# Moving three small jobs of a hybrid mixer from VectorE to ScalarE, and reordering scores, variance and a weight's low part

**Trace summary.** One profiled execution on the slowest core, in us unless ns is written; L12 is line 12 of the kernel. 1 busy time (PEld: TensorE's weight loads), 2 busy tenths in 40 slices (PEclk: granted clock), 3 DMA queues, 4 the chain that ended last, 5 costly groups with the idle time before them and its releaser, 6 DMA issues.

```text
span 874.9 us, 14119 instructions
## 1 busy us (share of the span) xinstructions
PE 851.3 (97%) x5418; PEld 760.9 (87%) x5418; DVE 704.7 (81%) x905; ACT 568.7 (65%) x673; POOL 48.1 (5%) x99
## 2 busy tenths in 40 slices
PE   9999899999999999999999999999999999999995
PEld 8987899999999999978987888878788888888783
DVE  6999978655655448999878988888888998888888
ACT  7638886433444337469937777786877777877863
POOL 2001014000000000010102000000000000000031
PEclk9999999999999999999999999999999999999998
DMA  9920238997355547510456999999999999999981
GB/s 354 419 79 2 97 119 328 406 422 281 121 192 197 186 175 286 234 51 1 159 213 234 332 358 418 411 389 379 378 403 346 412 355 389 361 392 374 373 310 71
DMA packets 40009, 240.74 MB, mean 275 GB/s; under 512 B 5033, under 2 KB 5385, under 8 KB 19329
## 3 DMA queue, kind: packets, MB, share of 16 engines
q1 hardware_dynamic: 32864, 209.09, 62.1%
q0 software_dynamic: 5936, 27.19, 8.2%
q10 hardware_dynamic: 1152, 3.69, 1.0%
HBM read 215.01 MB, written 25.51 MB: 275 GB/s over the span
## 4 chain that ended last, share of the span: by engine, by line
PE 84%; DVE 10%; ACT 4%; issue 1%; POOL 0%; DVEq 0%; ACTq 0%; POOLq 0%
PE ps L532 11%; PE ps L533 10%; PE ps L534 10%; PE ps L864 9%; PE ps L866 9%; PE ps L865 9%; PE ps L880 4%; PE ps L878 4%; PE ps L879 4%; DVE low L343 2%; PE ps L573 2%; PE ps L886 1%; PE ps L546 1%; DVE xtok L1960 1%; PE ps L609 1%
## 5 line engine op out<-in xcount | busy, mean ns | idle before, releaser
L1757 DVE TENSOR_TENSOR elow<-raw,whi 128x2048 fp32r<-128x2048 f32 (+1 forms) x126 | 261.7, 2109 | 29.6 <-ACT whi L1250 29.1
L1250 ACT ACTIVATE whi<-raw 128x2048 fp32r<-128x2048 f32 (+1 forms) x144 | 250.1, 1781 | 45.4 <-PE ps L880 19.4
L993 ACT ACTIVATE whi<-raw 128x2048 fp32r<-128x2048 f32 (+1 forms) x58 | 105.7, 1824 | 112.2 <-PE ps L534 112.2
L343 DVE TENSOR_TENSOR low<-raw,whi 128x2048 fp32r<-128x2048 f32 (+2 forms) x66 | 131.6, 1996 | 41.6 <-ACT whi L993 41.6
L532 PE MATMUL ps<-nhi,whi 128*128 128x264 f32 x528 | 151.9, 288 | 3.6 <-DVE Cs L1726 3.1
L533 PE MATMUL ps<-nlo,whi 128*128 128x264 f32 x528 | 150.4, 285 | 0.0
L534 PE MATMUL ps<-nhi,low 128*128 128x264 f32 x528 | 149.8, 284 | 0.0
L864 PE MATMUL ps<-whi,ehi 128*128 128x512 f32 (+1 forms) x384 | 146.6, 382 | 0.8 <-DVE low L1757 0.3
L866 PE MATMUL ps<-whi,elo 128*128 128x512 f32 (+1 forms) x384 | 144.5, 376 | 0.0
L865 PE MATMUL ps<-elow,ehi 128*128 128x512 f32 (+1 forms) x336 | 126.3, 376 | 0.0
L532 PEld LDWEIGHTS ps<-nhi,whi 128*128 128x128 f32 x528 | 99.5, 189 | 4.9 <-DVE Cs L1726 3.5
(11 more groups left out here) (411 smaller groups left out, 1450.4 us busy)
## 6 DMA issues: line engine op xcount, KB each, us to landing
raw<-in_w_experts SPq DMA_DIRECT2D x104, 1024.0 KB, 6.9
raw<-in_w_dense SPq DMA_DIRECT2D x53, 1024.0 KB, 5.4
raw<-in_w_experts SPq DMA_DIRECT2D x32, 768.0 KB, 6.8
xs<-zero POOLq DMA_DIRECT2D x5, 2560.0 KB, 34.2
Cs<-in_state_c POOLq DMA_DIRECT2D x2, 2064.0 KB, 11.0
out_new_s<-Cs POOLq DMA_DIRECT2D x2, 2064.0 KB, 8.7
raw<-in_w_dense SPq DMA_DIRECT2D x8, 512.0 KB, 3.5
raw<-in_w_experts SPq DMA_DIRECT2D x8, 512.0 KB, 6.5
```

Of the source, the lines that this page charges most:

```text
L343: return engine.tensor_tensor(low[:, u % NRAW, part], raw[:, u % NRAW, part], whi[:, u % NHI, part].bitcast(F32), ALU.subtract)
L993: act.activation(whi[:, u % NHI, 0:n], raw[:, u % NRAW, 0:n], ACT.Copy).then_inc(hi_done, 1)
L1250: act.activation(high_slot(odd, c)[:, 0:kt * w], raw[:, c % NRAW, 0:kt * w], ACT.Copy).then_inc(hi_done, 1)
L1757: dve.tensor_tensor(low_slot(it, odd, c)[:, part], raw[:, c % NRAW, part], high_slot(odd, c)[:, part].bitcast(F32), ALU.subtract).then_inc ...
```

**Old kernel.**

| | us |
|---|---|
| three runs: median (lowest to highest) | 875.25 (874.28 to 877.16) |
| the profiled execution: its own time, span | 876.65, 874.9 |
| TensorE busy | 851.3 (97%) |
| TensorE weight loads busy | 760.9 (87%) |
| VectorE busy | 704.7 (81%) |
| ScalarE busy | 568.7 (65%) |
| GpSimd busy | 48.1 (5%) |

**Task.**

```
a   = conv31(xa * sigmoid(ga));  a_out = silu(group_layernorm(a))          # branch A
cb  = silu(conv4(xb)); q, k, v = headwise(...)                             # branch B
s   = (q k^T) * exp(dmat - m_t);  num = s v + w_inter * (q C)
h   = num / max(|den|, exp(-m_t));  hb = head_layernorm(h)
C_new = decay * C + sum(g k v)                                             # per sample: 8 memories
b_out = sigmoid(z) * (hb + skip * cb)
xc  = conv4(xc); h_c = rglru(xc); c_out = h_c * gelu(gc)                   # branch C
y   = concat(a_out, b_out, c_out) @ w_out
```

**Change tried.** The first tap of convolution A and of convolution C is made on ScalarE, and VectorE goes on from tap 1; taps 26 and 27 of A come before the copy of q. The scores wait for the exponents (`R_dve`) instead of their exponentials. ScalarE makes the values of the samples before the gates' square root and the squares of A, and splits values and keys later. TensorE makes the variance of A between two tiles of z's second unit, and its way back after them. The denominators of both token tiles are one operation, and the normed heads of the samples are made by ScalarE. In the tail, one weight's parts come ahead of ScalarE's decay and VectorE's sum of the first memories.

```
-TAPS = (0, 26, 31)
+TAPS = (1, 27, 28, 31)
...
+        shift = gs[:, :]
...
             def mixer_scores(l):
-                pe.wait_ge(S["E_done"], l + 1)
+                pe.wait_ge(S["R_dve"], 3 * (l + 1))
...
             def mixer_numerator(l):
                 pe.wait_ge(S["lna_xm"], l + 1)
-                pe.wait_ge(S["v1_done"], 3 * (l + 1))
-                pe.wait_ge(S["nq_out"], l + 1)
+                pe.wait_ge(S["v1_done"], 3 * l + 2)
                 pe.wait_ge(S["P_done"], l + 1)
                 for h in range(H):
                     ...
+                pe.wait_ge(S["v1_done"], 3 * (l + 1))
+                pe.wait_ge(S["nq_out"], l + 1)
...
             def mixers(l):
                 group(20 * l + 3, nhi, nlo, (0,), (1,))
+                mixer_numerator(l)
+                group(20 * l + 3, nhi, nlo, (1,), (0,))
                 lna_variance(l)
-                mixer_numerator(l)
+                group(20 * l + 3, nhi, nlo, (1,), (1,))
                 lna_back(l)
-                group(20 * l + 3, nhi, nlo, (1,), (0, 1))
...
             # ScalarE, layer(l)
                 last.then_inc(S["diag_b"], 1)
+                act.wait_ge(S["apad_done"], l + 1)
+                for i in range(2):
+                    last = act.activation(ac[:, i, 0:TP], apad[:, i, 0:TP], ACT.Identity, scale=A_(l, 0, i), bias=A_(l, 31, i))
+                last.then_inc(S["diag_b"], 1)
...
                 act.activation(gg[:, :, :], gg[:, :, :], ACT.Gelu_apprx_tanh).then_inc(S["gg_done"], 1)
+                act.wait_ge(free[0], freed(20 * l + 2))
+                act.wait_ge(S["pads"], 8 * l + 3)
+                for i in range(2):
+                    last = act.activation(xcv[:, i, 0:TP], xcp[:, i, 0:TP], ACT.Identity, scale=C_(l, 0, i), bias=C_(l, 4, i))
+                last.then_inc(S["gg_done"], 1)
                 act.preload_act_table(ACT.Exp)
...
-                act.preload_act_table(ACT.Sqrt)
-                act.wait_ge(S["lna_xm"], l + 1)
-                act.activation(sga[:, :, :], ac[:, :, :], ACT.Square).then_inc(S["lna_sq"], 1)
                 # ... v1, both token tiles
-                act.wait_ge(S["rg_dve"], l + 1)
-                act.activation(tmp, tmp, ACT.Sqrt, scale=0.25).then_inc(S["rg_sqrt"], 1)
                 # ... v1, samples
-                # ... vs and ks, high parts
+                act.preload_act_table(ACT.Sqrt)
+                act.wait_ge(S["rg_dve"], l + 1)
+                act.activation(tmp, tmp, ACT.Sqrt, scale=0.25).then_inc(S["rg_sqrt"], 1)
+                act.wait_ge(S["lna_xm"], l + 1)
+                act.activation(sga[:, :, :], ac[:, :, :], ACT.Square).then_inc(S["lna_sq"], 1)
                 # ... lv square roots, lw
+                # ... vs and ks, high parts
...
                 act.activation(hr[:, :, :], hr[:, :, :], ACT.Sqrt, bias=LN_EPS).then_inc(S["sd_done"], 1)
+                act.wait_ge(S["var_done"], 2 * (l + 1))
+                act.wait_ge(S["num_ps"], l + 1)
+                for h in range(H):
+                    last = act.activation(ht[0:NB, 2, h * P:(h + 1) * P], nq[:, h, 0:P], ACT.Identity, scale=hr[0:NB, 2, h:h + 1], bias=shift[:, h:h + 1])
+                last.then_inc(S["h_norm"], 1)
...
                 act.activation(nhi[:, 2:6, :], cb[:, :, :], ACT.Copy).then_inc(S["y_hi"], 1)
+                hi(U + 10)
                 decay(0, (1, 2, 3))
                 spread(1)
-                hi(U + 10)
...
             # VectorE
             def conv_c(l):
-                # ... tap 0 by tensor_scalar, taps 1 to 3, then the samples
+                # ... the samples
+                dve.wait_ge(S["gg_done"], 2 * (l + 1))
+                # ... taps 1 to 3
...
                 conv_c(l).then_inc(S["xcv_done"], 1)
+                conv_a_taps(1)
                 dve.wait_ge(S["q_ps"], l + 1)
...
                 step(dve.scalar_tensor_tensor(ix[:, :, :], ix[:, :, :], 1.0, xcv[:, :, :], ALU.add, ALU.mult))
-                conv_a_taps(1)
+                conv_a_taps(2)
                 dve.wait_ge(S["E_done"], l + 1)
...
-                for j in (2, 0, 1):                     # denominators: three times two operations
+                for den, dst, low_ in dens:             # twice two: samples, both token tiles
                     step(dve.scalar_tensor_tensor(dst, den, -1.0, low_, ALU.mult, ALU.max))
-                    settle()
...
-                for j, (_, n) in enumerate(TILES):
+                dve.scalar_tensor_tensor(shift, mv[0:NB, 2, :, 0], -1.0, hr[0:NB, 2, :], ALU.mult, ALU.mult).then_inc(S["var_done"], 1)
+                for j, (_, n) in enumerate(TILES[0:2]):
                     for h in range(H):
                         last = dve.tensor_scalar(ht[0:n, j, h * P:(h + 1) * P], numerators(j, h)[:, 0:P], ...)
                 last.then_inc(S["h_norm"], 1)
...
+                lo(U + 10)
                 sample_states(0, 4)
-                lo(U + 10)
```

More of the change, by code:

```diff
@@ L388, in build @@
         nq = Cp[0:NB, :, :]
+        shift = gs[:, :]
+        ht = E[:, :, :].rearrange("p h c -> p (h c)").rearrange("p (t c) -> p t c", t=3)
         wt = E[:, :, :].rearrange("p a b -> p (a b)").rearrange("p (j h i) -> p j h i", j=3, h=H)
@@ L593, in conv_b @@
                 pe.wait_ge(free[1], freed(20 * l + 1))
-                pe.wait_ge(S["diag_b"], l + 1)
+                pe.wait_ge(S["diag_b"], 2 * l + 1)
                 for i in range(H):
@@ L722, in mixer_turn_back @@
             def mixer_turn_back(l):
-                pe.wait_ge(S["h_norm"], l + 1)
-                ht = E[:, :, :].rearrange("p a b -> p (a b)").rearrange("p (t c) -> p t c", t=3)
+                pe.wait_ge(S["h_norm"], 2 * (l + 1))
                 for h in range(H):
@@ L1161, in layer @@
                     act.activation(lw[0:n, planes, :, :], lv[0:n, planes, :].rearrange("p j (c o) -> p j c o", o=1).to_broadcast([n, m, 4, 64]), ACT.Copy).then_inc(S["lna_wide"], 1)
+                act.wait_ge(S["R_ps"], l + 1)
+                act.wait_ge(S["v1_done"], 3 * (l + 1))
+                act.activation(vs[0:NB, :, P + 1], v1[0:NB, 2, :, P], ACT.Copy)
+                act.activation(vs[0:NB, :, 0:P + 1], v1[0:NB, 2, :, :], ACT.Copy).then_inc(S["split_hi"], 1)
+                act.activation(ks[0:NB, :], ktok[0:NB, 2, :], ACT.Copy).then_inc(S["split_hi"], 1)
                 act.wait_ge(S["gcol_done"], l + 1)
@@ L1189, in layer @@
                 spread(0)
-                act.wait_ge(S["var_done"], l + 1)
+                act.wait_ge(S["var_done"], 2 * l + 1)
                 act.activation(hr[:, :, :], hr[:, :, :], ACT.Sqrt, bias=LN_EPS).then_inc(S["sd_done"], 1)
+                act.wait_ge(S["var_done"], 2 * (l + 1))
[3 more added lines that the diff above has]
+                last.then_inc(S["h_norm"], 1)
                 act.preload_act_table(ACT.Silu)
@@ L1208, in layer @@
                 act.wait_ge(S["cp_ps"], l + 1)
-                act.wait_ge(S["h_norm"], l + 1)
+                act.wait_ge(S["h_norm"], 2 * (l + 1))
                 act.activation(Cp[:, :, :].rearrange("p (b h) c -> p b (h c)", b=2), ps[:, 2:4, 0:2 * (P + 1)], ACT.Copy).then_inc(S["cp_out"], 1)
@@ L1425, in conv_c @@
             def conv_c(l):
[L1427 to L1433, removed]
                 k = CC - 1
@@ L1444, in conv_c @@
                 settle()
-                return dve.tensor_tensor(xcv[:, :, TP:T], xcv[:, :, TP:T], red[:, 0:2, :], ALU.add)
+                step(dve.tensor_tensor(xcv[:, :, TP:T], xcv[:, :, TP:T], red[:, 0:2, :], ALU.add))
+                dve.wait_ge(S["gg_done"], 2 * (l + 1))
+                for j in range(1, CC):
+                    for i in range(2):
+                        settle(1)
+                        last = dve.scalar_tensor_tensor(xcv[:, i, 0:TP], xcp[:, i, j:j + TP], C_(l, j, i), xcv[:, i, 0:TP], ALU.mult, ALU.add)
+                        if (j, i) != (CC - 1, 1):
+                            step(last)
+                return last
             def samples_conv_a(l):
@@ L1547, in conv_a_taps @@
                         for i in range(2):
-                            if j == 0:
-                                step(dve.tensor_scalar(ac[:, i, 0:TP], apad[:, i, 0:TP], A_(l, 0, i), A_(l, 31, i), ALU.mult, ALU.add))
-                            else:
[L1551 to L1556, removed]
+                            settle(1 - i if j == CA - 1 else 1)
+                            ins = dve.scalar_tensor_tensor(ac[:, i, 0:TP], apad[:, i, j:j + TP], A_(l, j, i), ac[:, i, 0:TP], ALU.mult, ALU.add)
+                            if j < CA - 1:
+                                step(ins)
+                            else:
+                                ins.then_inc(S["conv_a_done"], 1)
+                dve.wait_ge(S["diag_b"], 2 * (l + 1))
                 conv_a_taps(0)
@@ L1642, in layer @@
                 dve.tensor_tensor(ac[:, :, :], ac[:, :, :], ps[:, 2:4, 0:T], ALU.mult).then_inc(S["lna_done"], 1)
```

(11 more changed lines are left out.)

**Outcome.** About level: a run takes 0.17% more time than it did.

| | kernel before | changed kernel |
|---|---|---|
| median of 17 runs each (lowest to highest), us | 875.63 (874.28 to 877.16) | 877.18 (876.14 to 878.98) |
| ratio, 95% interval | | 1.0017 (1.0010 to 1.0024) |
| the profiled execution: its own time, span, us | 876.65, 874.9 | 878.38, 876.6 |

A forecast was written before the change was run, and what follows sets the result against it. TensorE, streaming nearly without a gap, could gain no more than its waits, behind which VectorE was the long chain. With some new waiting for the heads, 3 us per layer, 6 in all, gave 869.5 us, range 866 to 873.

The forecast's parts named there:

- the samples' normed heads: Norm of the samples' heads in both mixer layers: four VectorE operations of 328 ns leave, one small one comes, about 1.1 us net.
- the fewer denominator operations: Small denominator operations in the mixer layers: fewer of them give some 0.3 us.
- Scores ahead of exponentials: TensorE's wait at the scores goes; with late taps moved, 1.9 us less ahead, products and first z about 1.2 us earlier per layer.
- The variance inside z's second unit: In the mixer layers, the variance of A and its return hide behind z's second unit; no separate size given.
- The numerators' wait: Sample values no longer wait for the gate's square root on ScalarE; most of 1.3 us per layer at the numerators goes.
- The tail: Layer end: a weight's low part, 2.29 us, moves ahead of the sum releasing the third memory update; counted as 1 us.
- The first taps: Convolutions' first taps on ScalarE save VectorE two operations of about 471 ns each; a hand-over costs ScalarE as much: zero.
- The other side named in the forecast: Two ScalarE taps between GELU and table reload delay the gates 1 us per layer; about 878 us; slower given 0.06.

**Why the prediction was wrong.**

**The main cause.** The forecast was 3 us less per layer, 6 in all. It took VectorE for the chain from the products of scores to the samples' memories and counted every operation that left it as a gain, so the samples' normed heads, moved to ScalarE, stood as 1.1 us gained. That step failed: with the change ScalarE is the chain. In each layer ScalarE now waits 0.69 us for a small shift and spends 1.65 us on the heads before it loads the SiLU table. All times that follow are counted from the layer's gates, in the layer without half clock up to there. The square root of the heads' variance, ahead of that, comes 0.48 us earlier, 0.44 of it from the fewer denominator operations (0.3 was forecast). But the SiLU starts 1.84 us later, and VectorE's last product of y (the input of the output projection) 1.02 us later. VectorE does 1.1 us less on the heads and then waits 1.95 us for ScalarE's high part of A and 0.46 for its gate of z. From y's high part on ScalarE works 12.8 us without a gap, before and after, and the residual sum, which opens the dense block, comes 16.33 us after y in both kernels. So 1.02 us pass to the end of the first layer.

Two experiments show this at y in both directions. With the heads back on VectorE, y came 1.53 us earlier; with the heads alone put on ScalarE in the kernel before, y came 1.5 us later in both layers and the kernel took 0.50% more (0.34 to 0.66). In the time it shows less clearly. With the heads back the kernel took 878.10 us, ratio to the kernel before 1.0023 (1.0008 to 1.0039), no faster than the changed kernel (1.0017), at a mean granted clock of 0.986 to 0.990 in eleven of twelve runs where the changed kernel had 0.991 to 0.995. The later splits of values and keys on ScalarE cost nothing: put back, they left the ratio at 1.0017 and y where it was.

The Trainium skill, page "ScalarE: Activation LUTs", section "What ACT_TABLE_LOAD costs", gives 186 ns and 0.833 ns per element for an operation of this engine, about 93 ns more for each scale or bias that comes from memory, and 1283 ns for the table load itself. By those figures a head of 128 elements would be an estimated 479 ns. The trace agrees: 482 ns a head here, against 329 ns on VectorE before, and 1.28 us for the table.

**Scores ahead of exponentials: right in size, spent elsewhere.** The forecast was 1.2 us earlier for the products of the scores, with taps of convolution A worth 1.9 us moved from ahead of them. The taps were worth 1.6 (4.03 us of taps there before, 2.45 now). The products show 1.40 in the second layer (17.46 us from the gates instead of 18.86). In the first layer of the profiled run half clock stretched the samples' queries, just ahead of the scores, from 2.0 to 3.3 us, into the gap that the wait had left, and 0.33 us remained.

**The variance inside z's second unit: a loss, not hidden for free.** The forecast said that the variance of A and its way back hide there. TensorE now does two tiles of z between the numerators and the way back, so VectorE's product behind it starts 31.09 us from the gates, as before (31.13): the 1.40 us are gone again. With the variance and its way back each one tile earlier, everything from there to the residual sum came 0.7 us earlier and the kernel took 875.93 us, ratio to the kernel before 1.0002 (0.9988 to 1.0016).

**The numerators' wait: removed, without a gain that shows.** The forecast gave it most of 1.3 us per layer. 2.6 us of waiting are gone over both layers, but TensorE waits 1.6 us for the product behind the way back, where it waited 1.1 us at the way back before, and 2.7 us for the heads, where it was 1.4.

**The tail: 1 us forecast per layer, 1.2 in the second and none in the first.** Counted from y, the third update of the samples' memories comes 1.16 us earlier, because a weight's parts went ahead of ScalarE's decays and VectorE's sum. In the first layer the residual sum does not depend on it, but on ScalarE's 12.8 us. In the second TensorE waits for it: with the old order put back, that wait grew from 0.4 to 2.7 us and the router's first matmul came 1.1 us later. There this gain pays for the late y, which is why the second layer stands still (68.9 us from gates to router instead of 69.0).

**The first taps: zero, as forecast.** ScalarE makes those of convolution C (1.09 us) where it had waited 1.00 us for the gates; the gates start 63.60 us into the span instead of 63.59.

**The other side named in the forecast** was a delay of the gates by those taps. It did not come. Its 878 us lie near the measured 877.2, but that is luck: the side that came, ScalarE late for y, was not named.

**The mean clock is not the difference between the two kernels, but it blurs it.** The mean granted clock was 0.9927 over 46 runs of the kernel before and 0.9929 over 17 of the changed one. At like clocks the changed kernel is about 1 us slower: medians 876.33 to 875.45 us at 0.994, 878.37 to 877.38 at 0.992, 877.58 to 876.53 at 0.991. That agrees with the 1.02 us at y. What differs is what a stretch at half clock costs. At the samples' queries the kernel before has one in its second layer, where a wait hid it; the changed kernel has one in its first layer, where no wait was left, and 0.8 of the 1.85 us by which the first residual sum is late go with it. And half clock does decide what a repair is worth. With the heads back on VectorE and the way back earlier, y came 2.2 us earlier and the median was only 875.76 us, ratio 0.9994 (0.9977 to 1.0010), with runs from 871.70 us at a mean clock of 0.998 to 881.11 at 0.981. At 0.992 two of its runs took 874.44 and 874.50 us, where the medians were 877.38 before and 878.37 for the changed kernel; its one run at 0.991, 876.99 us, lies between those two kernels' 876.53 and 877.58.

An estimate for all kernels at one clock comes from a straight line of time against mean clock, with one slope for all 122 runs (0.49 us for 0.001; single kernels give 0.23 to 0.72). By it the changed kernel is 1.4 us above the kernel before. Against the changed kernel the heads back on VectorE are worth 0.8 us, the earlier variance and way back 0.9, both together 2.6. So each repair acts on time in the direction in which it acts on y, and both together most, as far as such a line can be trusted: what a stretch at half clock costs depends on where it falls.

What stays open: why the kernels with the earlier y have more half clock behind it. In the profiles of seven of the kernels TensorE waits for the heads in both layers. Half clock began within some 3 us behind that wait in all four layers where it was 2.3 or 1.8 us (heads back on VectorE, alone and with the earlier way back), in three of the six where it was 1.4 (the changed kernel among them), and in none of the four where it was 0.8 or 0.7. Whether that wait is the reason was not tried. Open too is why half clock fell twice more in the profiled run with the heads alone on ScalarE: its span was 6.2 us longer than before, 1.5 in each layer from the late y and 3.2 in two stretches at a mean granted clock of 0.76 and 0.79.

**What to carry to other kernels.**

An engine with 65% busy time can still have no time to spare at the one place where work is put: look up what ended its idle time there and what stands behind it in its program order, above all a table load and what others wait for. Work that takes 1.1 us off one engine and puts 1.65 us on another, ahead of something on the path, is a loss even if the first engine was the chain. An earlier start pays only if nothing was put in between: follow it to the next point where the paths join, as here at the way back of the variance, and do so for each layer, since the first layer's end hung on the residual sum and the second's on the memories. And judge a repair by runs at like mean clocks: here the spread that goes with the clock (871.7 to 881.1 us for one kernel) is larger than what a repair is worth.

**What the runs showed of the hardware.**

A wait can hide a stretch at half clock, and with the wait gone the stretch costs time. In the second layer of the kernel before 64 small matmuls took 3.2 us at a granted clock of 0.83 (390 to 400 us) where its first layer took 2.0 at 1.00; the wait behind them was 0.19 instead of 1.71 us, and VectorE's products of the scores were done at 18.86 us from the gates in both. In the changed kernel, which has no such wait, the same matmuls took 3.3 us in the first layer (0.81 in 76 to 82 us) and 2.0 in the second, and the products were done at 18.53 and 17.46 us. The spread of one kernel's runs goes with the clock: 872.73 us at 0.997 and 880.53 at 0.986 with the heads on VectorE, 874.98 at 0.997 and 879.4 at 0.986 with the earlier way back. The Trainium skill, page "TensorE: Matmul & The Clock Gate", section "Part 1: The HAM clock gate", says that the monitor behind the two rates runs freely and is not reset at a kernel's start. The runs fit that as far as they go: the mean clock of one kernel differs by up to 0.017 from run to run (0.981 to 0.998), and in the profiles half clock at the queries falls into the first layer, the second, both or neither. No run here shows the monitor itself.
